# Token-row final norm, modulation columns in banks of their own, and moved operands in a two-layer hybrid trunk

**Profile.** The page is one execution under the profiler, slowest core; times in us unless marked ns, Lnnn a source line. Parts: engine busy times, 40 slices in busy tenths (PEclk is TensorE's granted clock), DMA queues, the critical chain, the costliest instruction groups (busy, mean ns, idle before and its releaser), DMA issues.

```text
span 1381.9 us, 17367 instructions
## 1 busy us (share of the span) xinstructions
PE 1334.5 (97%) x6251; PEld 1085.1 (79%) x6251; DVE 811.6 (59%) x1188; ACT 561.5 (41%) x840; POOL 57.4 (4%) x96
## 2 busy tenths in 40 slices
PE   6899998899999999999999999999999999999998
PEld 5677776686888888888868888887778888888785
DVE  5755447567665666445678777775765545552323
ACT  6465554334333333212155555553343333332213
POOL 2200000000000000000100000000000000000000
PEclk9999998999999999999999999999999999999999
DMA  9343341063455445455722222223523333332222
GB/s 348 112 141 95 104 137 46 1 184 89 141 149 150 137 143 146 143 178 174 236 78 77 76 64 75 62 76 106 169 77 91 95 103 91 96 101 92 89 94 76
DMA packets 191684, 160.38 MB, mean 116 GB/s; under 512 B 5271, under 2 KB 165224, under 8 KB 191634
## 3 DMA queue, kind: packets, MB, share of 16 engines
q1 hardware_dynamic: 179376, 116.87, 27.9%
q0 software_dynamic: 11856, 42.68, 10.3%
q10 hardware_dynamic: 402, 0.16, 0.0%
HBM read 157.59 MB, written 2.10 MB: 116 GB/s over the span
## 4 chain that ended last, share of the span: by engine, by line
PE 90%; DVE 6%; ACT 3%; issue 1%; DMA 0%; POOL 0%; DVEq 0%; ACTq 0%; POOLq 0%
PE proj L1554 60%; PE z L1554 22%; PE obank L1554 3%; PE misc L1554 3%; DVE ada_sum L1100 1%; DVE w_lo L1005 1%; DVE soft L1192 0%; DVE normed L1038 0%; DMA rstd<-ffn_conv_b 0%; DVE hT_lo L1044 0%; ACT w_hi L618 0%; PE z L2048 0%; ACT q_sb L738 0%; DVE xT L1369 0%; PE z L2026 0%
## 5 line engine op out<-in xcount | busy, mean ns | idle before, releaser
L1554 PE MATMUL proj<-hT_hi,w_hi 128*128 128x512 f32 x1112 | 441.9, 398 | 7.0 <-DVE hT_lo L1044 3.6
L1005 DVE TENSOR_TENSOR w_lo<-w_raw,w_hi 128x1024 fp32r<-128x1024 f32 x189 | 231.2, 1224 | 347.6 <-ACT w_hi L618 347.6
L1554 PE MATMUL proj<-hT_lo,w_hi 128*128 128x512 f32 x1112 | 434.1, 390 | 1.3 <-DVE hT_lo L1128 1.3
L1554 PE MATMUL proj<-hT_hi,w_lo 128*128 128x512 f32 x1112 | 434.2, 391 | 0.0
L618 ACT ACTIVATE w_hi<-w_raw 128x1024 fp32r<-128x1024 f32 x191 | 202.2, 1060 | 453.2 <-PE proj L1554 266.0
L1554 PEld LDWEIGHTS proj<-hT_hi,w_hi 128*128 128x128 f32 x1112 | 209.4, 188 | 58.7 <-DVE hT_lo L1044 6.8
L1554 PEld LDWEIGHTS proj<-hT_lo,w_hi 128*128 128x128 f32 x1112 | 209.5, 189 | 45.2 <-DVE hT_lo L1128 1.7
L1554 PEld LDWEIGHTS proj<-hT_hi,w_lo 128*128 128x128 f32 x1112 | 209.4, 188 | 44.4
L1554 PE MATMUL z<-gated_hi,w_hi 128*128 (+1 forms) x264 | 105.7, 400 | 0.1
L1554 PE MATMUL z<-gated_hi,w_lo 128*128 (+1 forms) x264 | 104.2, 395 | 0.0
L1554 PE MATMUL z<-gated_lo,w_hi 128*128 (+1 forms) x264 | 104.2, 395 | 0.0
(11 more groups left out here) (301 smaller groups left out, 1636.2 us busy)
## 6 DMA issues: line engine op xcount, KB each, us to landing
ada_raw<-ada_w POOLq DMA_DIRECT2D x80, 512.0 KB, 4.1
w_raw<-ffn_w_gate SPq DMA_DIRECT2D x44, 512.0 KB, 3.8
w_raw<-ffn_w_up SPq DMA_DIRECT2D x44, 512.0 KB, 3.9
w_raw<-ffn_w_down SPq DMA_DIRECT2D x44, 512.0 KB, 3.3
w_raw<-hg_w_in SPq DMA_DIRECT2D x32, 512.0 KB, 4.1
ada_first<-ada_w SPq DMA_DIRECT2D x16, 512.0 KB, 10.6
w_raw<-ab_w_in SPq DMA_DIRECT2D x14, 512.0 KB, 4.9
w_raw<-ab_w_out SPq DMA_DIRECT2D x8, 512.0 KB, 4.7
```

Of the source, the lines that this page charges most:

```text
L1005: nc.vector.tensor_tensor(w_lo[:, slot, :], w_raw[:, slot, :], w_hi[:, slot, :].bitcast(F32), ALU.subtract).then_inc(lo_done, 1)
L1554: return nc.tensor.matmul(dst, weights_ap, moving, start=start, stop=stop, skip_group_check=True)
```

**Timings so far.**

- time, median of three runs: 1384.71 us (1384.05 to 1384.78)
- profiled execution: own time, span: 1383.8 us, 1381.9 us
- TensorE, VectorE, ScalarE, GpSimd busy: 1334.5, 811.6, 561.5, 57.4 us
- mean granted TensorE clock: 0.988
- 40 to 50 us: TensorE busy, granted clock: 6.06 us, 0.77
- 200 to 240 us: 32.80 us, 0.87
- 240 to 270 us: 24.16 us, 0.94
- 690 to 720 us (norm 2): 28.74 us, 0.89
- 1360 to 1382 us: 15.47 us, 0.88

**Computes.**

```python
for l in range(2):
    sh1, sc1, g1, sh2, sc2, g2 = split(silu(c) @ ada_w[l] + ada_b[l], 6)      # 12 modulation groups, 0 to 11
    h = rms_norm(x, norm_mix_g[l]) * (1 + sc1) + sh1
    y = stick_window_mixer(h) if l == 0 else hgrn2_mixer(h)   # layer 0: 8 stick-breaking heads, 8 window heads
    x = x + g1 * y
    h = rms_norm(x, norm_ffn_g[l]) * (1 + sc2) + sh2
    x = x + g2 * (gelu(causal_conv3(h @ w_gate[l])) * (h @ w_up[l])) @ w_down[l]    # inner width 2816
return rms_norm(x, final_g)
```

**Modification.** The final norm works on token rows: the residual chunks are scaled by the gain and transposed (four of them during the second half of the last down projection), the sums of squares are taken per token row, and the root scales the rows as they leave PSUM, half on ScalarE and half on VectorE, to four stores. The quad's low parts move from GpSimd to VectorE. The quad's banks are permuted, and six of eight key clears come later. One projection unit leaves head 2 and the last one goes into head 7, window heads 0 and 1 start there, and two pieces of the output projection stand around the last window head's transposes. Modulation group 4 gets a bank of its own, groups 9 and 10 are formed in and behind the recurrence, and four repeated matmuls are issued at norm 2 and four ahead of the second quad half.

```diff
-KEEP_CLOCK = {1: 4, 3: 2}
+KEEP_CLOCK = {1: 4, 2: 4, 3: 2}
...
-    ("A", 2), ("T", 1), ("u", WQ), ("B", 2), ("u", WQ + 1), ("C", 2),
+    ("A", 2), ("T", 1), ("u", WQ), ("B", 2), ("C", 2),
     ("A", 3), ("u", SQ + 2), ("B", 3), ("u", SK + 2), ("C", 3),
-    ("A", 4), ("u", SV + 2), ("B", 4), ("T", 2), ("u", WQ + 2), ("C", 4),
+    ("A", 4), ("u", SV + 2), ("B", 4), ("T", 2), ("u", WQ + 1), ("C", 4),
     ("A", 5), ("u", SQ + 3), ("B", 5), ("u", SK + 3), ("C", 5),
-    ("A", 6), ("u", SV + 3), ("B", 6), ("T", 3), ("u", WQ + 3), ("C", 6),
-    ("A", 7), ("L", 0), ("B", 7), ("C", 7),
+    ("A", 6), ("u", SV + 3), ("B", 6), ("T", 3), ("u", WQ + 2), ("C", 6),
+    ("A", 7), ("u", WQ + 3), ("B", 7), ("L", 0), ("L", 1), ("C", 7),
...
-GAP_MODS = {2: (9, 10), 3: (11,)}
+GAP_MODS = (4, 9, 10, 11)
 MOD_COLUMNS = [(), (), (), (0, 1), (2, 3), (4, 5), (6,), (7,)]
-HEAD_BLOCKS = [2, 2, 2, 2, 2, 2, 3, 3]
+HEAD_BLOCKS = [2, 2, 2, 2, 2, 3, 3, 2]
...
+        out_nat = ada_sum
+        fin_x = [ada_raw[:, dc // 2, 512 * (dc % 2):512 * (dc % 2) + 512] for dc in range(6)] + [h32[:, 0, :], h32[:, 1, :]]
...
-        quad_banks = [proj[0], proj[1], obank, zb[0]]
+        quad_banks = [zb[0], proj[0], proj[1], obank]
...
+        fin_banks = [[zb[2], zb[3], obank, misc], [proj[0], proj[1], zb[0], zb[1]]]
...
+            for i in range(TB - 1):
+                sp.wait_ge(fin_act, i + 1)
+                sp.wait_ge(fin_dve, i + 1)
+                sp.dma_start(out[0, i * P:(i + 1) * P, :], out_nat[:, i, :]).then_inc(out_done, 16)
+            sp.wait_ge(out_last, 16)
+            sp.wait_ge(out_done, 48)
...
-            for u in range(len(QUAD)):
-                pool.wait_ge(hi_done, u + 1)
-                hi, lo = (w_hi[:, u, :], w_lo[:, u, :]) if u < 2 else (quad_hi[u % 2], quad_lo[u % 2])
-                nc.gpsimd.tensor_tensor(lo, w_raw[:, u % 2, :], hi.bitcast(F32), ALU.subtract).then_inc(quad_low, 1)
...
-                root(n)
-                if not last:
+                    root(n)
...
+            act.wait_ge(fin_sum, 1)
+            nc.scalar.activation(fin_rstd[:, 0:TB], misc[:, 0:TB], ACT.Ln, bias=EPS, scale=1.0 / D).then_inc(fin_log, 1)
+            act.wait_ge(fin_log, 1)
+            nc.scalar.activation(fin_rstd[:, 0:TB], fin_rstd[:, 0:TB], ACT.Exp, scale=-0.5).then_inc(rstd_done, 1)
+            act.wait_ge(rstd_done, 4)
+            for i in range(TB):
+                src = fin_banks[0][i][:] if i < TB - 1 else out_nat[:, i, 0:512]
+                if i == 0:
+                    act.wait_ge(fin_full, 1)
+                nc.scalar.activation(out_nat[:, i, 0:512], src, ACT.Copy, scale=fin_rstd[:, i:i + 1]
+                                     ).then_inc(fin_act, 1)
+            act.wait_ge(fin_act, TB)
+            act.wait_ge(fin_dve, TB)
+            act.dma_start(out[0, (TB - 1) * P:TB * P, :], out_nat[:, TB - 1, :]).then_inc(out_last, 16)
...
+            def quad_split(u):
+                dve.wait_ge(hi_done, u + 1)
+                hi, lo = (w_hi[:, u, :], w_lo[:, u, :]) if u < 2 else (quad_hi[u % 2], quad_lo[u % 2])
+                nc.vector.tensor_tensor(lo, w_raw[:, u % 2, :], hi.bitcast(F32), ALU.subtract).then_inc(quad_low, 1)
...
+            def gap_mod(g, bank):
+
+                at = GAP_MODS.index(g) + 1
+                dve.wait_ge(gap_full, at)
+                nc.vector.tensor_tensor(mod[:, g, :], bank[:, 0:DC], bias_col[:, g * DC:(g + 1) * DC], ALU.add
+                                        ).then_inc(gap_free, 1)
...
             nc.vector.tensor_tensor(lower[:, 0, :], gamma[0], gamma[1], ALU.subtract).then_inc(small_ready, 1)
+            quad_split(0)
             first_columns(0)
             first_low(0)
+            quad_split(1)
             first_block(1, 0)
             for dc in range(1, HALVES0):
                 first_low(dc)
                 first_block(1, dc)
             for i in range(HALVES0, DC):
                 first_block(1, i)
+            quad_split(2)
             first_columns(1)
             first_low(HALVES0)
+            quad_split(3)
...
+            clear_keys(range(0, 1))
...
+                    clear_keys(range(1, 4))
                 elif kind == "u":
-                    split(u + 2, u % 2)
+                    if b != WQ + 3:
...
                 elif kind == "L":
-                    window_max(0)
-                    ada_blocks(1)
-                    window_norm(0)
-                    ada_blocks(HEAD_BLOCKS[SB_HEADS - 1] - 1)
+                    window_max(b)
+                    if b:
+                        window_norm(0)
                 elif kind == "C" and b % 2:
                     dve.wait_ge(pv_done, b + 1)
                     nc.vector.tensor_copy(oT0[:, b // 2, :], obank[:]).then_inc(o_free, 1)
 
 
-            window_max(1)
+            window_norm(1)
             window_max(2)
+            split(U_OUT0 + 1, 1)
...
-                    if n == 1 and o in (2, DC - 1):
-                        mod_group(3 if o == 2 else 4)
+                    if n == 1 and o == 2:
+                        mod_group(3)
+                    if n == 1 and o == DC - 1:
+                        gap_mod(4, obank)
+                    if n == 3 and o == 2:
+                        gap_mod(10, zb[1])
...
+                def final_scale(dc):
+
+                    dve.wait_ge(x_new, 8 * n + dc + 1)
+                    nc.vector.tensor_scalar(fin_x[dc], xT[:, dc, :], fin_g[:, dc:dc + 1], None, ALU.mult
+                                            ).then_inc(fin_y, 1)
...
+            for i in range(TB):
+                dve.wait_ge(fin_full, 2 + i)
+                nc.vector.tensor_scalar(out_nat[:, i, 512:D], fin_banks[1][i][:], fin_rstd[:, i:i + 1], None,
+                                        ALU.mult).then_inc(fin_dve, 1)
...
-                if n in GAP_MODS:
-
-                    for i, g in enumerate(GAP_MODS[n]):
-                        pe.wait_ge(ada_used, DC * (g - 1))
-                        for dc in range(DC):
-                            last = mm(obank[:, i * DC + dc:i * DC + dc + 1],
-                                      ada_sum[:, g % 4, dc * P:(dc + 1) * P], ones[:, 0:1], True, True)
-                    last.then_inc(gap_full, 1)
+                if n == 3:
+                    gap_columns(11, obank)
                 for _ in range(KEEP_CLOCK.get(n, 0)):
                     mm(zb[3][:], ones, sumsq[:], True, True)
...
+            def gap_columns(g, bank):
+                pe.wait_ge(ada_used, DC * (g - 1))
+                for dc in range(DC):
+                    last = mm(bank[:, dc:dc + 1], ada_sum[:, g % 4, dc * P:(dc + 1) * P], ones[:, 0:1], True, True)
+                last.then_inc(gap_full, 1)
...
+            pe.wait_ge(x_new, 6)
+            keep_clock(zb[3], 4)
...
+                if h < SW_HEADS - 1:
+                    window_transposes(h)
+                    window_values(h - 1)
+                    if h + 2 < SW_HEADS:
+                        window_logits(h + 2)
+                else:
+                    window_values(h - 1)
+                    unit_pair(U_OUT0, h_base["o0"], range(0, 2))
+                    window_transposes(h)
+
+            unit_pair(U_OUT0, h_base["o0"], range(2, 4))
             window_values(SW_HEADS - 1)
-            unit_pair(U_OUT0, h_base["o0"], range(2, DC - 1))
+            unit_pair(U_OUT0, h_base["o0"], range(4, DC - 1))
...
+                def final_sums(src, first=False):
+                    if first:
+                        misc_wait("fin")
+                        pe.wait_ge(misc_free, MISC_AT["fin"] + 1)
+                    for i in range(TB):
+                        last = mm(misc[:, i:i + 1], src[:, i * P:(i + 1) * P], ones[:, 0:1], start=first and i == 0)
+                    return last
...
+                def final_transposes(part, blocks, dcs):
+                    for i in blocks:
+                        for dc in dcs:
+                            at = (dc % 4) * P
+                            last = nc.tensor.transpose(fin_banks[part][i][:, at:at + P],
+                                                       fin_x[dc][:, i * P:(i + 1) * P], ident)
+                    return last
...
+                if layer:
+                    pe.wait_ge(fin_y, 4)
+                    pe.wait_ge(gap_free, len(GAP_MODS))
+                    misc_wait("fin")
+                    final_transposes(0, range(TB - 1), range(4)).then_inc(fin_full, 1)
+                    final_transposes(0, range(TB - 1, TB), range(4)).then_inc(misc_full, 1)
...
+                pe.wait_ge(sq_done, 8 * (n - 1) + 7)
+                final_sums(square[:, 0, :])
+                pe.wait_ge(fin_y, 6)
+                final_transposes(1, range(2), range(4, 6))
+                pe.wait_ge(sq_done, 8 * n)
+                final_sums(square[:, 1, :]).then_inc(fin_sum, 1)
+                pe.wait_ge(fin_y, DC)
+                for i in range(2):
```

(122 more changed lines are left out.)

15 lines of the change are left out of this document (1 added, 14 removed).

**Predicted.** TensorE, busy 97% of the span, was taken as the bound. Start 8, window heads 5, norm 1 1, norm 2 2.5 and tail 5.5 sum to 22 us, kept as 21.5: 1363 us, range 1355 to 1372.

**Outcome.** New time over old: 0.9821, so faster.

The changed kernel takes 1359.78 us (median of four runs, 1358.29 to 1360.04) against 1384.38 us before, a ratio of 0.9821 with a 95% interval of 0.9804 to 0.9838. The forecast of 1363 us, 1355 to 1372, holds it.

The account below looks back on a forecast made before the run.

Parts of the forecast that it names:

- tail: From last residual update to the end: 13.8 us plus about 3 of store become about 5.5; 2.5 of transposes added; net 5.5 us.
- start: Kernel start: TensorE's waits for modulation sum (3.9 us) and key copy (2.8 us) and slow accumulations shrink; 8 us gained.
- window heads: Window heads: three waits of 6.5 us for normalised probabilities shrink; the projection lost from head 2 costs about 1; net 5 us.
- norm 1: At norm 1: modulation group 4 in its own bank gains 1 us.
- norm 2: At norm 2, granted clock 0.89 over 30 us: four repeats in place of sixteen columns return about 2.5 us.
- The bound: Whole kernel: TensorE is busy 97% of the span, so only holes between matmuls, slow-clock stretches and the tail can pay.
- three mechanisms: Start: subtraction moved to VectorE returns 4.4 us; columns at fast clock, kept by repeats; key copy's bank stops blocking first logits.
- The third mechanism: Start: the modulation columns run at the fast clock, and the repeats keep it so for the second quad.
- The contrary way: Accumulations slow for another reason than GpSimd: 5 us subtraction and 2.5 us transposes pure cost, about 1390 us; slower: 0.02.

**Why the forecast held, and where it was wrong.**

The total was forecast 3.2 us too high (1363 against 1359.78). That it is so close is luck in part: the step on the tail failed by about 5 us, and a gain of about 6 us that was not in the sum made up for it. By the traces before and after, the 23.7 us between the two spans divide so (the share of the matmuls that read moved buffers is taken in part from the trace of a kernel without the spacer told of below):

| step | forecast, us | by the traces, us |
|---|---|---|
| start, to head 0's last logits | 8 | 8.6 |
| window heads, to the first residual update | 5 | 5.4 |
| norm 1 | 1 | 1.0 |
| norm 2, to the root of norm 3, less the next row's share | 2.5 | 1.8 |
| matmuls that read moved buffers | not in the sum | 6.3 |
| tail | 5.5 | 0.7 |

**The bound.** The forecast held that TensorE is nearly full, and that only its holes, its slow stretches and the tail can pay. That was right for the holes and wrong as a complete list. What it left out is the place of the gated operands (the inputs of the down projections) in SBUF. The change declares a spacer of 128 bytes per partition that nothing uses; it moves them, and the down projections' matmuls then run at 1.36 us per six instead of 1.40. With the spacer alone taken out the kernel took 1365.88 us: 6.1 us, a quarter of the measured 24.6. I had not read the declaration of the spacer as a change of anything.

**The tail, forecast at 5.5 us net.** This is the step that failed, in three sizes of one term. With the old final norm put back alone the kernel took 1359.72 us: no gain. First, the old tail was measured from a residual update at 1364.97 us, which is the last but one; the last started at 1366.36, so 1.4 us of it ran beside matmuls. Second, the store behind the last eviction was kept at 3 us. From the last update to the end of the last eviction at 1353.18 us pass 5.7 us, near the 5.5 forecast, but then 5.0 us of store. The stretches of the changed kernel, with the DMA share and GB/s as the last two columns, show why:

```profile
1352.00:1353.00 1.00, 0.28 (x2) 0.00 (x0) 1.00 (x2) 0.91 (x2) 0.00 (x0) 0.50 0.90 356
1353.00:1354.00 1.00, 0.00 (x0) 0.00 (x0) 0.18 (x1) 0.00 (x0) 0.00 (x0) 0.50 1.00 401
...
1356.00:1357.00 1.00, 0.00 (x0) 0.00 (x0) 0.00 (x0) 0.00 (x0) 0.00 (x0) 0.50 1.01 401
```

No token row is ready before its root, so all 2.10 MB go out in the last 6 us, with the DMA engines full at about 400 GB/s: 2.10 MB at that rate are 5.2 us. The old order spread its stores between its evictions. Third, 2.5 us of work were allowed ahead of the last update. It cost 4.15: the first transposes wait 2.1 us for scaled chunks and run for 1.7, and the column sums come on top. Against the old norm, 5.05 us back and 4.15 paid leave about 1 us in the traces and nothing in the times.

**The start, forecast at 8 us.** Right in size (the lead at head 0's last logits is 8.55 us), and two of its three mechanisms were right. With the subtraction of the first four weight units (the quad) back on GpSimd alone the kernel took 1363.19 us; with the quad's old banks and the early key clears back alone it took 1363.20. That is 3.4 us each, where the forecast had 4.4 and 2.8.

The forecast read the five modulation accumulations before as 2.15 us each beside GpSimd. That is a mean over two kinds: three ran alone in 1.28 or 1.29 us, and the two beside GpSimd's subtraction took 3.32 and 3.18. The Trainium skill states the mechanism ("SBUF — State Buffer", section "Who interferes with whom"): a VectorE instruction with two SBUF inputs takes its second one through a read interface shared with GpSimd, and contends with a GpSimd instruction that reads SBUF. This trace agrees: the accumulation has two SBUF tensors as inputs, and with no subtraction on GpSimd the same five take 6.84 us instead of 10.77.

The third mechanism failed in the profiled execution. The modulation columns did run at the fast pace, 1.95 us for sixteen instead of 3.57. Four repeated matmuls behind them were to keep the clock up for the quad's second half, but it had already fallen (0.50 from 44 to 46 us). They took 2.06 us there, against 1.18 at full clock, and that half started 1.95 us later than in a kernel without repeats.

**The window heads, forecast at 5 us.** The lead grows by 5.35 us there (13.90 less 8.55). With the old order put back alone the kernel took 1367.34 us, 7.6 us more. TensorE's waits for probabilities shrank from 6.5 to 1.5 us as forecast, and one of 3.2 us for `softplus`, which the forecast did not count, is gone. New waits of 3.4 us for the copy of head 5's output and of 2.6 us that the profile puts down to issue give part of it back. What the projection moved out of head 2 costs was not measured alone.

**Norms 1 and 2, forecast at 1 and 2.5 us.** Norm 1 came out in size: the lead grows by 1.02 us from output projection 0 to the root of norm 1, and a wait of 0.9 us for the modulation at the bank of the norm's sum is gone; the modulation group's own bank was not undone alone. Norm 2 was forecast too high, and its growth of 2.76 us to the root of norm 3 hides this. In the traces the repeats at norm 2 hold 1.93 us of it (by a kernel without them), and 0.97 us of this stretch is the faster pace of the second output projection (by a kernel without the spacer). In the times, all repeats together are worth 0.2 us, less than the noise.

**The contrary way.** The forecast named one way to end slower: that the accumulations were slow for another reason than GpSimd. It did not come true. With GpSimd's work alone put back, the accumulation that ran beside it took 3.23 us again, the five ended 3.4 us later, and the median rose by 3.4 us.

So the main causes of the 24.6 us are, by what each costs when it alone is undone, the order at the window heads (7.6), the place of the gated operands (6.1), the subtraction taken from GpSimd (3.4) and the quad's banks with the later key clears (3.4). These amounts need not add up to the gain: the order at the window heads costs 7.6 us when undone, while the lead from the kernel before grew by 5.35 there. The modulation columns' share is read from the traces only; it was not undone alone.

**What to carry to other kernels.**

Declarations count as changes: when a diff moves buffers, compare the pace of the matmuls that read them, six in a row, before anything else. Do not take the mean of a merged row as the price of one instruction: 10.77 us for five were three of 1.28 and two of 3.2. A norm at the end that scales whole token rows releases no byte before its last sum, so price its store at the full output over the DMA rate (here 2.10 MB at about 400 GB/s), and charge the work that it moves into the matmul stream with the waits it brings (here 2.1 us). Repeats that hold the clock paid at norm 2, where TensorE without them waited 4.2 us at a stretch. At the start, where it waited 0.37 us without them, four repeats at the slow clock took 2.06 us and were themselves the delay.

**What the runs showed of the hardware that was not expected.**

- The pace of float32r matmuls of 128x512 depended on where their moving operand lies. By the declared sizes 122,240 bytes per partition stand ahead of the gated operands before, and 122,368 with the spacer, which is a multiple of 256; six took 1.40 and 1.36 us. The matmuls of the second output projection on bank z, whose operands the same spacer moves, went from 394 or 395 to 389 ns. One pair of places was tried, so which alignment matters stays open.
- VectorE instructions beside a GpSimd subtraction were stretched far beyond double: with the subtraction on GpSimd an affine step of 128x512 took 2.48 us instead of 0.55, and an accumulation of 128x1024 took 3.23 us instead of 1.28.
- The start varies by about 2 us between executions with the same instructions there: the second quad half began at 44.02 us without the spacer and at 46.23 in the changed kernel. In the latter TensorE had waited 0.53 us for the modulation sum a little earlier; the granted clock then fell to 0.50, and eight transposes took 1.88 us instead of 1.07. The kernel with the old final norm waited 0.53 us too and shows the same slow stretch; the other changed kernels waited about 0.3 us or less there, and their transposes took 1.07. No run varied this wait alone, so that it is the cause is not shown.
